# Two heads in the first search of a PEER layer, value gathers moved forward, scale rows spread by TensorE, and decoding sums by halving additions

### What does this kernel compute?

```python
def peer_ffn(h, w_q, sub_keys, u, v):
    q = (h @ w_q).reshape(bsz, s, PEER_HEADS, 2, PEER_HALF)          # 8 heads, two halves
    scores = einsum('bshpd,pkd->bshpk', q, sub_keys)                 # 128 keys per half
    s_top, i_top = lax.top_k(scores, 16)
    cand = (s_top[..., 0, :, None] + s_top[..., 1, None, :]).reshape(bsz, s, 8, 256)
    best, c_idx = lax.top_k(cand, 16)
    i1 = take_along_axis(i_top[..., 0, :], c_idx // 16, -1)
    i2 = take_along_axis(i_top[..., 1, :], c_idx % 16, -1)
    expert = i1 * 128 + i2
    gates = softmax(best)
    act = einsum('bthkd,btd->bthk', u[expert], h)
    return einsum('bthk,bthkd->btd', gates * gelu(act), v[expert])   # 16,384 experts, rows of 1,024
...
h = layer_norm(ALPHA * h + attention(h, mem), ln2_g, ln2_b)
h = layer_norm(ALPHA * h + peer_ffn(h), ln3_g, ln3_b)
```

### What does the change do?

Tile 0 is searched in groups of two, three and three heads: the first ahead of the first gather, the second over slots 1 to 24, the third over slots 25 to 60. The first eight v gathers are issued in slots 12 to 19 of GpSimd's order, and the next v gather comes in slot 28, where it was. The u block of slot 7, whose place in the ring holds keys of the score tables, goes to another buffer, so that the wait for these tables moves to slot 15. The rows of the norms' gains are no longer loaded as 128 copies (2 MB): four columns of 8 are loaded, and in slots 10 to 13 TensorE spreads each by eight multiplications with the identity and ScalarE copies the result. In the decoding of picks, for every tile, a reduction over 16 candidates becomes four additions of halves.

```diff
-FIRST_HEADS = 3
+FIRST_HEADS = 2
+HEAD_GROUPS = (range(0, 2), range(2, 5), range(5, 8))
+SECOND_AT, THIRD_AT, SECONDS_END = 1, 25, 61
+EARLY = 12
+GAINS_AT = VALUES_AT + 9
...
+        def first_chunks_at(slot):
+            spans = ((1, SECOND_AT, THIRD_AT), (2, THIRD_AT, SECONDS_END))
+            return [(group, c) for group, begin, end in spans for c in range(CHUNKS)
+                    if begin + c * (end - begin) // CHUNKS == slot]
...
         def u_row(g):
             at = g % U_RING
+            if g == U_NEAR + KEYS_ROW:
+                return h2[:, 1, :]
...
                 for slot in range(SLOTS):
-                    if slot == VALUES_AT + KC:
-                        sp.wait_ge(first_done, FIRST_ALL)
-                        sp.dma_start(ln[:, :, :], a["ln"]).then_inc(ln_loaded, 16)
...
-                    if g == U_NEAR + KEYS_ROW:
+                    if g == U_RING + U_NEAR + KEYS_ROW:
                         pool.wait_ge(first_done, VALUE_TABLE)
...
                         for n in range(first, first + SIDE):
-                            if n >= LAG or t > 0:
+                            if t == 0 and EARLY <= n < EARLY + V_RING:
+                                gather_v(0, 0, n - EARLY)
+                            if n >= LAG + V_RING or t > 0:
                                 gather_v(*lagged(t, s, n))
...
+                def spread_gain(w):
+                    if w == 0:
+                        pe.wait_ge(ln_loaded, 16)
+                        pe.wait_ge(first_copied, FIRST_ALL)
+                    elif w >= 2:
+                        pe.wait_ge(ln_made, w - 1)
+                    for k in range(KC):
+                        last = pe.matmul((acc, small)[w % 2][:, k * P:(k + 1) * P],
+                                         ln_cols[:, KC * w + k:KC * w + k + 1].to_broadcast([P, P]), ident[:, :],
+                                         start=True, stop=True)
+                    last.then_inc(ln_spread, 1)
...
+                def keep_gain(w):
+                    act.wait_ge(ln_spread, w + 1)
+                    act.activation(ln[:, w, :], (acc, small)[w % 2][:, :], ACT.Copy).then_inc(ln_made, 1)
...
                         if c in (34, 37):
-                            link(dve.tensor_reduce(ihalf[half][:, picks].rearrange("p (h k) -> p k h", h=G),
-                                                   w4.rearrange("p j k h -> p k h j"), AX, ALU.add), pick_step)
+                            for step in (1, 2, 4):
+                                pairs = w4.rearrange("p (m two r) k h -> p m two r (k h)", two=2, r=step)
+                                link(dve.tensor_tensor(pairs[:, :, 0, 0, :], pairs[:, :, 0, 0, :], pairs[:, :, 1, 0, :],
+                                                       ALU.add), pick_step)
+                            link(dve.tensor_tensor(ihalf[half][:, picks].rearrange("p (h k) -> p k h", h=G),
+                                                   w4[:, 0, :, :], w4[:, TOPK // 2, :, :], ALU.add), pick_step)
...
                 for c in range(CHUNKS):
-                    top_picks(0, c, range(FIRST_HEADS), 1)
+                    top_picks(0, c, HEAD_GROUPS[0], 1)
...
                         dot(t, s, n)
-                        if t == 0 and 1 <= n <= CHUNKS:
-                            top_picks(0, n - 1, range(FIRST_HEADS, PHEADS), 2)
+                        for group, c in first_chunks_at(PICKS * t + n):
+                            top_picks(0, c, HEAD_GROUPS[group], group + 1)
                         if n % TOPK == 2 and n > TOPK:
                             weigh(t, s, n // TOPK - 1)
```

More of the change, by code:

```diff
@@ L55 @@
 CELLS = sum(rows * width for _, rows, width in BANDS)
-FIRST_HEADS = 3
+FIRST_HEADS = 2
+HEAD_GROUPS = (range(0, 2), range(2, 5), range(5, 8))
+TURNS = len(HEAD_GROUPS)
+SECOND_AT, THIRD_AT, SECONDS_END = 1, 25, 61
 CHUNKS = 40
@@ L1448, in attend_and_retrieve @@
         comb = sb("comb", [P, QUAD], F32)
+        ln_cols = sb("ln_cols", [P, 4 * KC], F32)
         idx_v = sb("idx_v", [P, KEPT, PICKS], mybir.dt.int32)
@@ L1499, in attend_and_retrieve @@
         wqT_loaded, ln_loaded = sem("wqT_loaded"), sem("ln3_loaded")
+        ln_spread, ln_made = sem("ln_spread"), sem("ln_made")
         first_done, first_copied = sem("first_done"), sem("first_copied")
@@ L1585, in chunks_at @@
                     if c * CHUNK_SLOTS // CHUNKS == slot - begins(f) - STAGE_SLOTS]
+        group_starts = [hs[0] * TOPK for hs in HEAD_GROUPS]
+        def first_chunks_at(slot):
+            spans = ((1, SECOND_AT, THIRD_AT), (2, THIRD_AT, SECONDS_END))
+            return [(group, c) for group, begin, end in spans for c in range(CHUNKS)
+                    if begin + c * (end - begin) // CHUNKS == slot]
         def keeps_at(slot):
@@ L1705, in load_last_h2 @@
                                  ).then_inc(last_loaded, 16)
-                for dst, source in ((iota[:, :], a["iota"]), (norm2, a["ln"][:, 0:2, :]), (keys[:, :], a["keysT"])):
+                for dst, source in ((iota[:, :], a["iota"]), (norm2, a["ln"]), (keys[:, :], a["keysT"])):
                     sp.dma_start(dst, source).then_inc(consts_loaded, 16)
+                sp.dma_start(ln_cols[:, :], a["ln_cols"]).then_inc(ln_loaded, 16)
                 sp.dma_start(wqT, a["wqT"]).then_inc(wqT_loaded, 16)
@@ L1748, in gather_u @@
                     g = PICKS * t + n
-                    if t == 0 and n in (0, FIRST_HEADS * TOPK):
-                        pool.wait_ge(idx_ready, 1 if n == 0 else 2)
+                    if t == 0 and n in group_starts:
+                        pool.wait_ge(idx_ready, group_starts.index(n) + 1)
                     elif n == 0:
-                        pool.wait_ge(idx_ready, t + 2)
-                    if g == U_NEAR + KEYS_ROW:
+                        pool.wait_ge(idx_ready, t + TURNS)
+                    if g == U_RING + U_NEAR + KEYS_ROW:
                         pool.wait_ge(first_done, VALUE_TABLE)
@@ L1764, in gather_v @@
                         pool.wait_ge(first_done, VALUE_TABLE)
-                    if t == 0 and n in (0, FIRST_HEADS * TOPK):
-                        pool.wait_ge(idx_v_ready, 1 if n == 0 else 2)
+                    if t == 0 and n in group_starts:
+                        pool.wait_ge(idx_v_ready, group_starts.index(n) + 1)
                     elif n == 0:
-                        pool.wait_ge(idx_v_ready, t + 2)
+                        pool.wait_ge(idx_v_ready, t + TURNS)
                     if final_place(g) == 0:
@@ L1823, in front @@
                         if f == 1:
-                            pe.wait_ge(first_copied, FIRST_ALL)
+                            pe.wait_ge(ln_made, 4)
                         to_T(h1).then_inc(h1T_made, 1)
@@ L2041, in _ @@
                 key_scores(range(FIRST_HEADS), (wide[:, 0:512], wide[:, 512:1024])).then_inc(first_done, 1)
-                pick_queries((4, 5, 6, 7, 3)).then_inc(pq_made, 1)
+                pick_queries((4, 5, 6, 7, 2, 3)).then_inc(pq_made, 1)
                 score_table(1, SCORES_A + 1)
@@ L2064, in body @@
                             value_table(slot - VALUES_AT)
+                        if GAINS_AT <= slot < GAINS_AT + 4:
+                            spread_gain(slot - GAINS_AT)
                         if slot == TURN_AT:
@@ L2141, in front @@
                         if f > 0:
-                            act.wait_ge(idx_ready, f + 1)
+                            act.wait_ge(idx_ready, f - 1 + TURNS)
                         for c, half in enumerate((wide[:, 0:D], small[:, :])):
@@ L2161, in keep @@
                     if n == 0:
-                        act.wait_ge(idx_ready, f + 2)
+                        act.wait_ge(idx_ready, f + TURNS)
                         act.wait_ge(gates_made, f)
@@ L2298, in body @@
                             norm3(t)
-                        if t == 0 and n == 34:
-                            gate_exps(range(FIRST_HEADS, PHEADS), 2)
                         slot = PICKS * t + n
+                        for group, c in first_chunks_at(slot):
+                            if c == 33:
+                                gate_exps(HEAD_GROUPS[group], group + 1)
                         for f, stage in stages_at(slot):
@@ L2305, in body @@
                             copy_value_table(slot - VALUES_AT)
+                        if GAINS_AT <= slot < GAINS_AT + 4:
+                            keep_gain(slot - GAINS_AT)
                         for f, c in chunks_at(slot):
                             if c == 33:
-                                gate_exps(range(PHEADS), f + 2)
+                                gate_exps(range(PHEADS), f + TURNS)
                         for f, part in keeps_at(slot):
@@ L2350, in weigh @@
                     dve.wait_ge(gelu_done, PHEADS * t + h + 1)
-                    if h == 0 or (t == 0 and h == FIRST_HEADS):
-                        dve.wait_ge(gates_ready, 1 if t + h == 0 else t + 2 if h == 0 else 2)
```

(13 more changed lines are left out.)

### What does the profiler show before the change?

The page is one execution under the profiler, slowest core; times in us unless marked ns, Lnnn a source line. Parts: engine busy times, 40 slices in busy tenths (PEclk is TensorE's granted clock), DMA queues, the critical chain, the costliest instruction groups (busy, mean ns, idle before and its releaser), DMA issues.

```text
span 3430.6 us, 40438 instructions
## 1 busy us (share of the span) xinstructions
PE 2900.3 (85%) x14096; PEld 1938.7 (57%) x14096; DVE 2262.3 (66%) x4939; ACT 1090.4 (32%) x2864; POOL 1846.2 (54%) x1672
## 2 busy tenths in 40 slices
PE   9999999999999667767766437799999879999994
PEld 7878876666655323323332205477776646777771
DVE  3450027877219778988888888965656787665665
ACT  3420025455123334333334213332222322332222
POOL 3342211222005777777777667775656676666665
PEclk9999999999999888888887756899999977999997
DMA  4322236333257999999999999999999999999998
GB/s 148 128 90 93 98 110 229 108 98 113 98 222 278 409 409 409 398 410 397 404 396 409 409 396 386 409 409 409 409 409 410 409 409 399 409 410 409 409 409 345
DMA packets 312860, 1089.82 MB, mean 318 GB/s; under 512 B 33233, under 2 KB 56401, under 8 KB 309345
## 3 DMA queue, kind: packets, MB, share of 16 engines
q0 software_dynamic: 221184, 805.40, 59.2%
q1 hardware_dynamic: 91488, 282.04, 21.7%
HBM read 1051.59 MB, written 35.72 MB: 317 GB/s over the span
## 4 chain that ended last, share of the span: by engine, by line
PE 26%; DMA 22%; DVE 9%; POOL 9%; issue 5%; ACT 1%; POOLq 0%; DVEq 0%; ACTq 0%
DMA arena<-in_v_dram,idx_v 18%; PE small L1926 8%; PE acc L1808 6%; POOL arena L1773 6%; PE wide L1943 6%; DMA arena<-in_u_dram,idx 3%; DVE arena L2343 2%; POOL arena L1757 2%; PE wide L1848 1%; DVE far_rows L2343 1%; PE small L1914 1%; POOL far_rows L1757 1%; PE wide L1833 1%; DVE idx_v L2573 1%; DVE arena L2615 1%
## 5 line engine op out<-in xcount | busy, mean ns | idle before, releaser
L1773 POOL DMA_INDIRECT arena<-in_v_dram,idx_v x752 | 784.8, 1044 | 446.9 <-PE acc L1808 248.1
L1808 PE MATMUL acc<-arena 128*32 128x512 f32 x3008 | 500.5, 797 | 409.1 <-DMA arena<-in_v_dram,idx_v 373.3
L1757 POOL DMA_INDIRECT arena<-in_u_dram,idx x480 | 510.2, 1063 | 365.6 <-DVE idx L2576 190.0
L1808 PEld LDWEIGHTS acc<-arena 128*32 128x32 f32 x3008 | 104.0, 131 | 671.7 <-issue 579.8
L1926 PE MATMUL small<-pwq 128*128 128x256 f32 x2048 | 468.5, 383 | 1.6 <-ACT memory_tables L2204 1.6
L1926 PEld LDWEIGHTS small<-pwq 128*128 128x128 f32 x2048 | 388.7, 191 | 83.0 <-issue 28.6
L2343 DVE CUSTOM_DVE_ANT_0 arena<-arena,wide 128x1024 f32<-128x1024 f32 x294 | 354.8, 1215 | 101.4 <-DMA arena<-in_u_dram,idx 98.4
L1757 POOL DMA_INDIRECT far_rows<-in_u_dram,idx x288 | 307.5, 1068 | 119.1 <-issue 73.5
L2343 DVE CUSTOM_DVE_ANT_0 arena<-arena,h 128x1024 f32<-128x1024 f32 x186 | 224.3, 1221 | 156.0 <-DMA arena<-in_u_dram,idx 155.6
L2214 ACT ACTIVATE arena<-small 128x256 f32<-128x256 f32 x128 | 49.3, 385 | 658.9 <-PE small L1926 658.9
L2103 ACT ACTIVATE arena<-comb,w_v 128x32 f32<-128x32 f32 x768 | 199.7, 311 | 164.5 <-PE acc L1808 108.1
(11 more groups left out here) (376 smaller groups left out, 5009.7 us busy)
## 6 DMA issues: line engine op xcount, KB each, us to landing
pwq<-in_uT_dram SPq DMA_DIRECT2D x128, 512.0 KB, 9.1
pwq<-in_v_dram SPq DMA_DIRECT2D x128, 512.0 KB, 6.8
arena<-in_w_nat_dram SPq DMA_DIRECT2D x6, 2048.0 KB, 8.9
nat_dram<-stage SPq DMA_DIRECT2D x48, 256.0 KB, 2.2
arena<-in_v_dram,idx_v POOLq DMA_INDIRECT x752
scanT_dram<-stage SPq DMA_DIRECT2D x22, 512.0 KB, 2.9
arena<-in_w_tr_dram SPq DMA_DIRECT2D x18, 512.0 KB, 3.9
arena<-csT_dram SPq DMA_DIRECT2D x8, 1024.0 KB, 5.3
```

The lines of the kernel that those rows point to most:

```text
L1757: pool.indirect_dma_start(out=u_row(g), out_offset=None, in_=peer_u, in_offset=bass.IndirectOffsetOnAxis(ap=idx[:, t % KEPT, n:n + 1], axis=0)
L1773: pool.indirect_dma_start(out=v_row(g), out_offset=None, in_=peer_v, in_offset=bass.IndirectOffsetOnAxis(ap=idx_v[:, t % KEPT, n:n + 1], a ...
L1808: last = pe.matmul(acc[c * QUAD:(c + 1) * QUAD, half * 512:(half + 1) * 512], spread_row(at), v_row(at)[:, half * 512:(half + 1) * 512], s ...
```

### How fast was the old version?

| | before |
|---|---|
| median of three runs | 3,432.93 us (3,431.4 to 3,438.95) |
| profiled execution, its time and its span | 3,432.62 us, 3,430.6 us |
| mean granted TensorE clock | 0.906 |
| busy: PE, DVE, ACT, POOL | 85%, 66%, 32%, 54% |
| DMA: bytes, mean rate | 1,089.82 MB, 318 GB/s |
| chain that ended last, by engine | PE 26%, DMA 22%, DVE 9%, POOL 9%, issue 5% |

### Faster or slower?

The kernel needs nearly the same time, 0.29% more.

The changed kernel takes 3,441.99 us (median of 11 runs, 3,441.22 to 3,446.52) against 3,431.51 us (11 runs) before: ratio 1.0029, 95% interval 1.0019 to 1.0038, some 10.5 us slower.

What follows compares the result with a forecast made beforehand. The prediction took the transfers to bound the kernel from 1,100 us to the end. From 3,433 us it added 10 us for blocks landed behind and took off 3 us for halving additions: 3,440 us, range 3,425 to 3,450 us.

Steps and rivals of the forecast that it cites:

- count the blocks landed: From 1,100 us to the end: transfers set the rate, 1.28 us per 0.524 MB block, so blocks landed by then decide.
- the first gather comes near 1,040 us: Ahead of the first gather, before at 1,048.39 us: search some 7 us shorter, queries and copies ahead of it 2 us.
- the first weighing waits for the gelus: VectorE at slot 18: waits for gelus that ScalarE runs only behind all value tables; 27 u and 8 v blocks land.
- four spreads at about 1.06 us: TensorE and ScalarE ahead of the gelus: four spreads, priced like transposes, with copies put the weighing near 1,100 us.
- the second group's decoding and regrouping: Eight slots without v gathers behind the stall: some 17 us of work slows dots; 17 blocks by 1,134 us, before 26.
- 3 us of credit for the halving additions: Decoding of picks, each tile: two reductions of 3.7 us perhaps 1.5 us less each, mostly hidden; 3 us credited.
- The term of the blocks: Gathers of the first tile: the new kernel ends about 8 landed blocks behind, a loss of 10 us.
- The strongest way to the other side: First tile: gelus not delayed and decoding leaving the ring full would give 3,422 us; chance of faster 0.25.
- the two gains as forecast, 9 us and 5 us: Ahead of the gathers: 7 us from the search and 2 us ahead of it; 5 us from the dropped scale-row load.

### Why the change made the kernel slower, as forecast, and which terms were mis-sized

The main cause of the 10.5 us (3,441.99 against 3,431.51 us): for the first tile the gathers, whose transfers then run at 402 to 409 GB/s up to 3,400 us, are starved twice. First, four spreads of scale rows (gains of the norms) by TensorE, each with a copy by ScalarE, stand ahead of the first gelus. The first weighing, which needs these gelus, comes 88.8 us behind the norm of the tile (an event that the change doesn't touch) instead of 80.3 us; the rings of eight u and eight v blocks are full by then, GpSimd waits 20.07 us for a dot (VectorE's product of a u block with h, which frees the block's place), and from 1,090 to 1,100 us the transfers move 2 GB/s. Second, the search of the next three heads lies over slots 1 to 24, so that its decoding, regrouping and gates fall between the dots just behind that wait; GpSimd issued five gathers in 12 us, and 219 GB/s moved from 1,101 to 1,134 us where 409 did before. With the scale rows loaded as before, the changed kernel took 3,434.4 us, 7.6 us less; with the second search finished in slot 17, 3,431.1 us, 10.9 us less; with both, 3,425.8 us, 0.25% under the 3,434.1 us of the kernel before as it ran beside that one. That last run shows that the rest of the change does gain, and that these two delays are what hid it. How much of this gain is the smaller first search, and how much the v gathers moved forward, these runs don't separate.

Point by point:

- Forecast: from 1,100 us on the transfers bound everything, so count the blocks landed. Right. Over seven kernels, the difference in blocks landed in the first 186 us behind the norm, times 1.28 us, gave the difference in time from the norm to the end within 1.4 us.
- Forecast: the first gather comes near 1,040 us, 7 us from the search and 2 us from what stands ahead of it. Right: 9.1 us sooner when counted from the norm (33.97 to 24.83 us), 6.8 us of it in the search and 2.3 us ahead of it.
- Forecast: the first weighing waits for the gelus, TensorE's chain up to them doesn't move, and 35 blocks land ahead of it. Right: TensorE's last value table ends 74.4 us behind the norm before and 74.3 us after, 27 u and 8 v gathers were issued by 1,082.6 us, and 18.4 MB, 35 blocks, had landed by 1,101 us.
- Forecast: four spreads at about 1.06 us, priced by transposes of the same size, delay the weighing by some 5 us. This step was mis-sized: counted from the norm the delay was 8.5 us. (The weighing stood at 1,101 us where 1,100 us was forecast, but the norm happened to come 2.2 us sooner in that execution.) Eight of these multiplications took 1.95 us and are recorded as 16 instructions, eight transposes took 1.06 us and are recorded as eight. A spread and the next follow each other at 1.79 us, four take 7.2 us where 4.2 us was forecast, and TensorE began the first only 1.2 us after the copy of the last value table.
- Forecast: the second group's decoding and regrouping, some 17 us, slow the dots, so that 17 blocks follow up to 1,134 us where before has 26, and the kernel is 8 blocks behind in the end. The mechanism is right: 15.7 us of such work stood among six dots from 1,101.1 to 1,124.2 us. The count was wrong: GpSimd did issue 17 gathers from 1,102.63 to 1,133.73 us, but only 7.2 MB, 13.8 blocks, landed, and 25.7 before. The terms as forecast don't give the 8 either: 35 + 17 against 30 + 26 blocks is 4. The traces give 7.4 blocks behind at 1,134 us (25.6 and 29.5 MB), 9.5 us, so the 8 held, but the 17 is not what gives it.
- Forecast: 3 us of credit for the halving additions, 1.5 us less for each reduction. This step failed as a gain in time. Each reduction became 1.8 us shorter, but with the additions alone in the kernel before the ratio was 1.0004 (0.9995 to 1.0014), a gain of 1.7 us at most. There the first gather came 1.8 us sooner and 1.4 more blocks had landed; the VectorE time saved in later tiles, 3.6 us each, left the rate of the transfers there as it was (404 and 402 GB/s).
- Forecast: 3,440 us, measured 3,442 us. Part of this closeness is luck. The term of the blocks was forecast as 10 us and is 9.5 us read at equal times of the two traces; but the norm came 2.2 us sooner in the changed kernel's execution, and counted from it the blocks are 11.9 us and the time lost 12.7 us, so the spreads priced 3 us too low do show. The credit of 3 us made the forecast too low as well. The interval of the measured loss, 6.5 to 13 us, doesn't decide between the two ways of counting.
- The strongest way to the other side was named as gelus that aren't delayed and decoding that leaves the ring full, with 3,422 us. The kernel with both repaired took 3,425.8 us; scaled by its ratio of 0.9975 to the 3,431.5 us of before it is 3,423 us. That it comes so close is in part chance: the 3,422 us counted on the load being dropped, and this kernel loads the rows again; and the two gains as forecast, 9 us and 5 us, would make 3,419 us if taken whole.

The moved v gathers are no part of the loss: with them put back the kernel took 3,444.6 us (4 runs), and its gathers behind the stall kept the same distances from the norm within 0.02 us. They help to fill the rings ahead of the stall, 293 against 266 GB/s, but GpSimd's later schedule is set by the dots. The Trainium skill, "DMA: Bandwidth & Descriptors", section "Anatomy of one DMA — SWDGE (gpsimd) path", says that DMA engines don't wait on semaphores: a wait happens on the issuing sequencer, before dispatch. The trace agrees: no gather is issued from 1,082.6 to 1,102.6 us, and the queues run dry behind it.

### What carries over to other kernels?

Where a later stretch is saturated, a start that comes sooner is worth what has landed when saturation begins, and no more than the next gate lets through: look for the first event that the earlier start doesn't move (here gelus behind another engine's tables), and count what the rings hold up to it. Work taken off the transfers and put on the engines in front of such a gate costs its full length: 8.5 us here, for a load of 2.1 MB that is 5 us at 409 GB/s beside running gathers and showed no cost in the stretch in which no gather was issued. And when work is spread over slots, place its heavy end in the wait ahead of the gate, not behind it: that one constant was worth some 10 us.

### What did the runs show of the hardware?

- Eight multiplications of 128 x 128 fp32 by the identity, with a stationary operand read from one repeated column, took 1.95 us; eight transposes of the same size took 1.06 us. The granted clock was 1.00 in both stretches (1,087.7 to 1,096.2 us and 1,096.3 to 1,097.5 us of the changed kernel), the higher of its two levels, 2.4 GHz. Two operations that look alike in the program differed by a factor of 1.8.
- A reduction of 2,048 bf16 values over a strided view took 3.64 us, 1.78 ns for a value; a multiplication of as many, 1,225 ns, 0.60 ns for a value.
- A load of 2 MB landed in 7.5 us beside idle gathers, and in 11.1 us (before) beside running ones, where the transfers moved 390 GB/s in all (1,085 to 1,105 us).
